# Three expert blocks to a turn and the first two output projections moved ahead, in a hybrid mixer and mixture-of-experts layer

### Which function is being tuned?

```python
h = _layer_norm(x) * (1.0 + sc1) + sh1
mix = _mixer(h, ...)            # concat([o_rec, o_att]) @ w_out
x = _layer_norm(ALPHA * x + gt1 * mix, ln1_g[l], ln1_b[l])
h = _layer_norm(x) * (1.0 + sc2) + sh2
ffn = _hier_moe(h, ...)         # top 2 of 32: silu(xb @ w1[e]) * (xb @ w3[e]) @ w2[e]
x = _layer_norm(ALPHA * x + gt2 * ffn, ln2_g[l], ln2_b[l])
```

### What does the change do?

Two things are changed.

Turns of three: the loops of GpSimd, ScalarE and VectorE over the blocks go three at a time, with three buffers for gathered rows and three for results (the third pair lies in space of small that is free by then). Gathers so run three blocks ahead, and a store has two more blocks before its buffer is wanted. The number of blocks is rounded up to a multiple of three, where it was rounded up to an even one.

Early projections: the gate gt1, which multiplied every tile of the output projection on VectorE, is folded into the weights w_out by eight GpSimd multiplications of 128x1024. The output projections of tiles 0 and 1 are placed between the small products of the last unit, the part that needs the last head last; ScalarE copies their results out of PSUM. The rows gt1, ln1_g, ln1_b and the first tile of x are loaded earlier. The two norms now share one form with two passes (subtract and gain, then scale and bias), in place of three passes in the first norm. Six tiles remain in the loop after the last unit, and their transposes and router products come a little later in TensorE's order. SyncE waits for six tiles in place of eight before it loads the next weights.

```diff
-            sp.wait_ge(mix_done, NT)
+            sp.wait_ge(mix_done, NT - EARLY)
...
+            pool.wait_ge(rows_in, 16 * 7)
+            arrived(pool, "wo0")
+            for i, s in enumerate((0, 3)):
+                if i:
+                    pool.wait_ge(piece_in[3], 16 * 8)
+                for m in range(4):
+                    w = slot(s)[:, m * D:(m + 1) * D]
+                    nc.gpsimd.tensor_tensor(w, w, gt1, ALU.mult).then_inc(wo_scaled, 1)
...
-            with pool.Fori(0, pairs) as j:
-                for s in range(2):
-                    pool.wait_ge(xT_ready, j * 2 + s + 1)
-                    nc.gpsimd.tensor_copy(pick[:, s:s + 1], slot_tok[:, bass.ds(j * 2 + s + 2, 1)]).then_inc(pick_ready, 1)
+            with pool.Fori(0, turns) as j:
+                for s in range(TURN):
+                    pool.wait_ge(xT_ready, j * TURN + s + 1)
+                    nc.gpsimd.tensor_copy(pick[:, s:s + 1], slot_tok[:, bass.ds(j * TURN + s + TURN, 1)]).then_inc(pick_ready, 1)
                     pool.wait_ge(pick_ready, picks)
                     pool.reg_add(picks, picks, 1)
                     gather(s)
...
+            def take_early(t):
+                for half in range(2):
+                    act.wait_ge(early_done, 2 * t + half + 1)
+                    nc.scalar.activation(x2[:, t, half * HALF:(half + 1) * HALF], bank(half), ACT.Copy).then_inc(early_out, 1)
...
-            def modulated_norm(t):
-
-                src, r = x2[:, t, :], rbuf[t % 2]
-                V.bn_stats(stats[:, 1, 0:6], src[:, 0:512])
-                link(V.bn_stats(stats[:, 1, 6:12], src[:, 512:1024]))
-                V.bn_aggr(mv[:, 1, :], stats[:, 1, :]).then_inc(var_ready, 1)
...
+            def gained_norm(src, between, dst, s, gain, bias):
+
+                V.bn_stats(stats[:, s, 0:6], src[:, 0:512])
+                link(V.bn_stats(stats[:, s, 6:12], src[:, 512:1024]))
+                V.bn_aggr(mv[:, s, :], stats[:, s, :]).then_inc(var_ready, 1)
                 n_norm[0] += 1
                 dve.wait_ge(var_ready, n_norm[0])
-                link(V.scalar_tensor_tensor(r, src, mv[:, 1, 0:1], sc2, ALU.subtract, ALU.mult))
+                link(V.scalar_tensor_tensor(between, src, mv[:, s, 0:1], gain, ALU.subtract, ALU.mult))
                 dve.wait_ge(rstd_ready, n_norm[0])
-                V.scalar_tensor_tensor(r, r, rstd[:, 1, :], sh2, ALU.mult, ALU.add).then_inc(n2_ready, 1)
+                return V.scalar_tensor_tensor(dst, between, rstd[:, s, :], bias, ALU.mult, ALU.add)
...
+                if t < EARLY:
+                    dve.wait_ge(early_out, 2 * t + 2)
+                else:
+                    dve.wait_ge(mix_done, t - EARLY + 1)
+                dve.wait_ge(xr_in[t % 2], 16 * (t // 2 + 2))
                 if t >= 2:
                     dve.wait_ge(n2_out[t % 2], 16 * (t // 2))
                     dve.wait_ge(t2_done, t - 1)
                 r = rbuf[t % 2]
-                V.tensor_tensor(r, bank(2 * (t % 2), 2), gt1, ALU.mult).then_inc(mix_read, 1)
+                V.scalar_tensor_tensor(r, xr[t % 2], ALPHA, x2[:, t, :] if t < EARLY else bank(2 * (t % 2), 2), ALU.mult, ALU.add).then_inc(mix_read, 1)
                 dve.wait_ge(mix_read, t + 1)
-                link(V.scalar_tensor_tensor(r, xr[t % 2], ALPHA, r, ALU.mult, ALU.add))
-                normalise(r, x2[:, t, :], 0)
-                link(V.tensor_tensor(x2[:, t, :], x2[:, t, :], g1, ALU.mult))
-                link(V.tensor_tensor(x2[:, t, :], x2[:, t, :], b1, ALU.add))
-                modulated_norm(t)
+                link(gained_norm(r, r, x2[:, t, :], 0, g1, b1))
+                if t == 0:
+                    dve.wait_ge(mod_in, 16 * 2)
+                gained_norm(x2[:, t, :], r, r, 1, sc2, sh2).then_inc(n2_ready, 1)
...
-                    dve.wait_ge(xg_in[1 - s], j * 16 + 16 + 16 * s)
-                    V.transpose(xT, xg[1 - s]).then_inc(xT_ready, 1)
-                    dve.wait_ge(y_done, j * 2 + s + 1)
+                    ahead = (s + 1) % TURN
+                    dve.wait_ge(xg_in[ahead], j * 16 + (16 if ahead else 32))
+                    V.transpose(xT, xg[ahead]).then_inc(xT_ready, 1)
+                    dve.wait_ge(y_done, j * TURN + s + 1)
                     dve.wait_ge(y_out[s], j * 16 + 16)
                     V.tensor_tensor(yo[s], bank(6)[:, 0:QW], gt2, ALU.mult).then_inc(y_scaled, 1)
...
+            wo = [slot(s).rearrange("p (m n) -> p m n", m=4) for s in (0, 3)]
+            EARLY_M = (0, 1, 2, 4, 5, 6, 7)
+            EARLY_AT = (3, 3, 3, 3, 2, 2, 0, 3, 3, 3, 3, 4)
+            early_steps = iter([(t, half, m) for t in range(EARLY) for half, m in
+                                [(0, m) for m in EARLY_M] + [(1, m) for m in EARLY_M] + [(0, 3), (1, 3)]])
+
+            def mix_step(t, half, m):
+                if m == EARLY_M[0] and t:
+                    pe.wait_ge(early_out, 2 * (t - 1) + half + 1)
+                if m == 4:
+                    pe.wait_ge(wo_scaled, 8)
+                if m == 3:
+                    pe.wait_ge(head_out, UNITS - 1)
+                step = M(bank(half), lhsT=mixT[:, m, t * P:(t + 1) * P], rhs=wo[m // 4][:, m % 4, half * HALF:(half + 1) * HALF],
+                         start=(m == EARLY_M[0]), stop=(m == 3))
+                if m == 3:
+                    step.then_inc(early_done, 1)
...
+                    if period == UNITS and part3 == 0:
+                        pe.wait_ge(wo_scaled, 4)
+                        z_free(Z_ALL)
+                        z_free(Z_ALL + 1)
...
+                            for _ in range(EARLY_AT[step]):
+                                t, half, m = next(early_steps)
+                                mix_step(t, half, m)
...
+            pe.wait_ge(early_out, 2 * EARLY)
+            for t in range(EARLY, NT):
+                if t >= EARLY + 2:
                     pe.wait_ge(mix_read, t - 1)
+                if t == NT // 2:
+                    pe.wait_ge(head_out, UNITS)
                 for half in range(2):
                     for m in range(8):
                         last = M(bank(2 * (t % 2) + half), lhsT=mixT[:, m, t * P:(t + 1) * P],
                                  rhs=wo[m // 4][:, m % 4, half * HALF:(half + 1) * HALF], start=(m == 0), stop=(m == 7))
-                    if half == 0 and t >= 2:
-                        route(t - 2)
+                    if half == 0:
+                        if t == 4:
+                            route(0)
+                            transpose_norm(1)
+                        if t == 6:
+                            route(3)
+                            transpose_norm(4)
+                        if t == 7:
+                            route(5)
                 last.then_inc(mix_done, 1)
-                if t:
-                    transpose_norm(t - 1)
+                if t == 3:
+                    transpose_norm(0)
+                if t == 4:
+                    route(1)
+                    transpose_norm(2)
+                if t == 5:
+                    route(2)
+                    transpose_norm(3)
+                if t == 6:
+                    route(4)
+                    transpose_norm(5)
+            transpose_norm(NT - 2)
```

More of the change, by code:

```diff
@@ L41 @@
 SETS = 4
+EARLY = 2
 MAX_BLOCKS = 2 * T // BLK + NE
 MAX_EXPERT = T // BLK
+TURN = 3
 AHEAD = [11, 10, 27, 22, 0, 20, 19, 2, 15, 5, 13, 7, 21, 18, 1, 23, 4, 25, 6, 12, 26, 3, 14, 8, 16, 9, 17, 24]
@@ L132, in block_kernel @@
         cut[0] = 0
[L133 to L139, removed]
+        b1, xr0, sc2, sh2, xr1, gt1, g1, h2T0, rbuf0, rbuf1, h2T1 = (part(D) for _ in range(11))
+        xr, rbuf, h2T = [xr0, xr1], [rbuf0, rbuf1], [h2T0, h2T1]
         cut[0] = tables0
@@ L180, in block_kernel @@
         rstd = bit(2, 1)
+        eps = bit(1)
+        spare = small[:, at[0]:at[0] + 2 * QW]
         lowc = bit(2, HEADS)
@@ L185, in block_kernel @@
         nbcols = bit(22)
-        norm, eps = bit(1), bit(1)
+        norm = bit(1)
         rel_src = bit(AH)
@@ L195, in block_kernel @@
         gpad, e8 = bit(NT, 8), bit(NT, 8)
+        assert at[0] >= 31 + 2 * QW
         gsel = bit(NT)
@@ L204, in block_kernel @@
         nmr = bit(2, 1)
+        xg.append(spare[:, 0:QW])
+        yo.append(spare[:, QW:])
         gidx = sb("gidx", [P, NT, 8], u32)
@@ L213, in block_kernel @@
         orderi = sb("orderi", [P, NE], i32)
-        paired = sb("paired", [P, 4], i32)
-        slot_tok = sb("slot_tok", [P, MAX_BLOCKS + 2], i32)
-        pick = sb("pick", [P, 2], i32)
+        turned = sb("turned", [P, 4], i32)
+        slot_tok = sb("slot_tok", [P, MAX_BLOCKS + TURN], i32)
+        pick = sb("pick", [P, TURN], i32)
         ps = ctx.enter_context(nc.psum_tensor("ps", [P, 8 * 512], f32))
@@ L255, in block_kernel @@
         mix_done, mix_read, xr_in, r_in, n2_ready, n2_out, t2_done, t2_evac, rt_done, rt_read = (
-            sem("mix_done"), sem("mix_read"), [sem("xr_in0"), sem("xr_in1")], sem("r_in"), sem("n2_ready"),
```

(118 more changed lines are left out.)

### Where does the old version spend its time?

How to read it: one execution, slowest core, us unless ns; L and a number is a source line. 1 busy time by engine, 2 the same in 40 slices (tenths; PEclk the granted TensorE clock), 3 DMA queues, 4 the chain that set the end, 5 groups by cost and what they waited for, 6 DMA issues and landing times.

```text
span 1430.7 us, 35792 instructions
## 1 busy us (share of the span) xinstructions
PE 1182.0 (83%) x15274; PEld 784.1 (55%) x15275; DVE 636.1 (44%) x1555; ACT 234.4 (16%) x467; POOL 134.7 (9%) x207
## 2 busy tenths in 40 slices
PE   5899999989999998799964888877765887687643
PEld 2435455535655555545544777766654776475421
DVE  4656466615556666368884222222220222122137
ACT  1200032223344444111210000000000000000012
POOL 0000100000000000000001111111110111011044
PEclk9998999989999998599977999999996999699777
DMA  9856500030000005223269699999999999999983
GB/s 323 316 185 235 210 25 1 1 118 0 1 1 1 0 1 177 72 90 108 88 265 404 249 368 369 349 336 339 349 354 364 357 342 353 360 362 356 362 308 126
DMA packets 101321, 308.47 MB, mean 216 GB/s; under 512 B 9035, under 2 KB 20459, under 8 KB 101149
## 3 DMA queue, kind: packets, MB, share of 16 engines
q1 hardware_dynamic: 74224, 255.86, 47.7%
q10 hardware_dynamic: 19292, 26.83, 5.3%
q0 software_dynamic: 7760, 25.18, 4.7%
HBM read 279.53 MB, written 28.33 MB: 215 GB/s over the span
## 4 chain that ended last, share of the span: by engine, by line
PE 48%; DMA 37%; DVE 9%; ACT 2%; issue 2%; SPq 1%; ACTq 1%; POOL 0%; DVEq 0%; POOLq 0%
DMA ring<-in_w 16%; PE ps L1309 14%; DMA area<-in_w 10%; PE ps L1516 8%; DMA hx<-in_w 8%; PE ps L1441 4%; PE ps L1557 3%; PE ps L1385 3%; PE ps L1568 2%; PE ps L1336 2%; PE ps L1275 2%; PE ps L1362 1%; PE ps L1444 1%; PE ps L1419 1%; SPq L358 1%
## 5 line engine op out<-in xcount | busy, mean ns | idle before, releaser
L1309 PE MATMUL ps<-hx,ring 128*128 128x512 f32 x544 | 261.4, 620 | 5.0 <-DVE hx L839 4.2
L1557 PE MATMUL ps<-ring,keep 128*32 128x128 f32 x5248 | 163.9, 285 | 26.5 <-DMA ring<-in_w 18.0
L1557 PEld LDWEIGHTS ps<-ring,keep 128*32 128x32 f32 x5248 | 154.4, 115 | 38.2 <-DMA ring<-in_w 20.5
L1309 PEld LDWEIGHTS ps<-hx,ring 128*128 128x128 f32 x544 | 100.9, 197 | 108.5 <-issue 107.6
L1184 DVE TENSOR_TENSOR area<-ps,area 128x256 f32<-128x256 f32 x78 | 33.1, 425 | 238.4 <-DMA y_d<-area 159.5
L1568 PE MATMUL ps<-ring,area 128*32 128x256 f32 x1312 | 85.7, 404 | 54.2 <-DVE area L1179 38.5
L1177 DVE TENSOR_TENSOR ones<-mean,ps 128x64 f32<-128x64 f32 x156 | 31.4, 201 | 219.4 <-PE ps L1557 184.7
L1516 PE MATMUL ps<-ring 128*128 128x512 f32 x256 | 115.6, 607 | 2.9 <-DVE ring L952 2.9
L1568 PE MATMUL ps<-area 128*32 128x256 f32 x1184 | 76.7, 399 | 46.9 <-DVE area L1179 35.5
L702 ACT ACTIVATE mean<-ps 128x128 f32<-128x128 f32 x78 | 21.6, 277 | 572.2 <-PE ps L1557 341.9
L1568 PEld LDWEIGHTS ps<-ring,area 128*32 128x32 f32 x1312 | 48.0, 115 | 82.5 <-issue 69.3
(11 more groups left out here) (264 smaller groups left out, 1375.9 us busy)
## 6 DMA issues: line engine op xcount, KB each, us to landing
ring<-in_w SPq DMA_DIRECT2D x48, 2048.0 KB, 14.0
area<-in_w SPq DMA_DIRECT2D x32, 2048.0 KB, 16.9
hx<-in_w SPq DMA_DIRECT2D x16, 2048.0 KB, 19.4
ring<-in_ada_w SPq DMA_DIRECT2D x12, 2048.0 KB, 9.9
ring<-in_w_in SPq DMA_DIRECT2D x5, 2048.0 KB, 9.1
y_d<-area ACTq DMA_DIRECT2D x78, 128.0 KB
y_d<-area POOLq DMA_DIRECT2D x8, 512.0 KB, 12.9
area<-in_x ACTq DMA_DIRECT2D x8, 512.0 KB, 4.2
```

Source lines behind the costliest of these rows:

```text
L1309: last = M(bank(z % 2), lhsT=stationary[:, k], rhs=hT[:, k, half * HALF:(half + 1) * HALF], start=(k == 0), stop=(k == KD - 1))
L1557: last = M(o[g * BLK:(g + 1) * BLK, 0:P], lhsT=xT[:, k * BLK:(k + 1) * BLK], rhs=W[:, k, g * P:(g + 1) * P], start=(k == 0), stop=(k == KD ...
```

### How long did it take before?

| | |
|---|---|
| median of 3 runs | 1433.48 us (1429.88 to 1434.01) |
| the profiled execution | 1432.55 us, span 1430.7 us, mean granted clock 0.918 |
| TensorE busy | 1182.0 us (83%) |
| VectorE busy | 636.1 us (44%) |
| ScalarE, GpSimd busy | 234.4 us (16%), 134.7 us (9%) |
| DMA | 308.47 MB, mean 216 GB/s |
| chain that ended last | PE 48%, DMA 37%, VectorE 9% |

### Faster or slower?

Faster: a run takes 0.97% less time than it did.

The changed kernel takes 1419.42 us (median of 5 runs, 1415.56 to 1423.01) against 1433.48 us (median of 5, 1429.88 to 1434.94). The ratio is 0.9903 with a 95% interval of 0.9887 to 0.9919: 14 us faster, half of what was forecast. The profiled execution after took 1415.56 us (span 1413.7 us), the fastest of its five, so differences between the two traces add up to 17 us.

What follows compares the result with a forecast made beforehand. TensorE was taken to bound the output projection and the DMA queues the expert stage. 1433.5 us minus 25 (early projections), minus 3 (norm), minus 1 (turns of three) gave about 1404 us, range 1393 to 1415.

Steps and rivals of the forecast that it cites:

- Which stretch is limited by what: TensorE busy without a gap in the output projection, 599 to 728 us; DMA queues the limit from 840 us, busy 0.94.
- Two tiles come out of the output projection: Early projections take the first two tiles, 30.73 us, out of the output projection ahead of the first expert block.
- The window grows by 4 to 7 us: Last unit's window of 40 us receives two tiles, giving TensorE some 42 us of work; it lengthens by 4 to 7 us.
- The fear that it stays at half: Last window: clock stays at half, two tiles cost 56 us, window ends 30 us later, total 1436 us; chance of slower 0.02.
- the sum: Whole kernel: 1433.5 minus 25 (early projections), minus 3 (norm), minus 1 (turns of three), about 1404 us.
- The norm behind the last tile: After the last output tile, VectorE's norm loses the gate's pass of 1.24 us and one more, some 3 us with waits.
- Turns of three, 0 to 4 us: Expert stage: removing VectorE's store waits, 159.5 us in 45 waits beside a busy DMA, gains 0 to 4 us.
- the net gain ahead of the experts: Before the first expert block: about 25 us from early projections and 3 us at the norm, so experts start about 28 us earlier.
- the 6 us in the sum: Growth of the last unit's window as subtracted from the 30.7 us of the two tiles, leaving about 25 us.

### Why half of the forecast gain came

The main cause of the measured outcome: the early projections give all of the gain, and give half of what was forecast because the work around them slowed down. With the early projections alone the kernel takes 1420.5 us against 1432.2 us before, and with turns of three alone 1432.7 us (ratio 1.0001, interval 0.9988 to 1.0013). The early projections take two tiles, 30.7 us, out of the output projection. In the two traces 8.0 us come back in the last unit's window, 4.4 us in the unit ahead of it, where GpSimd's multiplications hold up VectorE, and 5.5 us in the remaining six tiles, mostly in new waits of TensorE and a stretch at half clock. That leaves 12.8 us; 2.0 us in the last norm, the routing and the plan, and 2.2 us of small differences elsewhere, make the 17 us between the traces. The medians are 14 us apart.

**Which stretch is limited by what** was read rightly. The prediction said that TensorE bounds the output projection and the DMA queues bound the expert stage. From the first expert block to the end the traces took 655.8 us before and 654.4 us after, so whatever is won ahead of that block is kept, and little is won behind it.

**Two tiles come out of the output projection** was right for what it removes, 30.7 us, and wrong in what it took for granted: that the other six would run as they had. They took 104.0 us, where the eight less the first two had taken 98.5 us (129.2 minus 30.7). The first norm waited 4.00 us for ScalarE, which was issuing small loads; TensorE waited 1.42 us for a PSUM bank that VectorE had not read yet, and 1.78 us for a ScalarE copy placed behind the norm of the next tile. Behind the second wait its granted clock fell to 0.50 from 707 to 710 us, and the last half tile took 8.66 us where 6.88 us is usual. With GpSimd's last four multiplications left out both waits were there, but the clock stayed at 1.00, that half tile took 6.96 us and the six tiles 102.3 us. With two steps of TensorE's order moved (the first tile's transposes one tile earlier, one router product behind the last tile) the six tiles took 99.6 us; they then held one wait of 2.69 us, for the norm that ScalarE had delayed. That other kernel took 1418.0 us, which these runs can't tell from 1419.4.

**The window grows by 4 to 7 us**, said of the last unit's window into which the 32 early matmuls went, was right in mechanism and a little small: it grew by 8.0 us, from 39.2 to 47.2 us. TensorE's work in it was counted as 42 us and measured 42.0 us. The rest is idle time, 3.5 us of it at the start, where the first step waited until 567.10 us for both banks to be read. What that start alone costs, no run shows. With 20 of the 32 early matmuls left out the window took 37.1 us with TensorE busy 28.7 us, so the steps do lengthen it, though with few of them TensorE does not fill it. The clock stayed high, as said (0.96 in place of 0.55). The fear that it stays at half, so that the two tiles cost 56 us, the window ends 30 us later and the kernel takes 1436 us, did not come true. Its figures do not agree with each other either: 25.8 us of busy time and 56 us more are 42 us above the window's 40, and a window that ended 30 us later, with 30.7 us taken out, would have given about 1429 us.

**The eighth unit was not in the sum at all**, and this is the step that failed, together with the unchanged six tiles: the prediction put GpSimd's eight multiplications at nothing, without a reason. The first four, from 306 to 316 us, found VectorE idle; the last four run in the eighth unit, ahead of the window. The unit took 37.8 us in place of 33.4 us, and 37.8, 39.5 and 39.5 us in three other traces that hold the same multiplications. Without the last four it took 33.35 us, with as much GpSimd work again 45.7 us, and that last kernel took 1429.6 us in place of 1419.4. While GpSimd multiplies 128x1024, a VectorE operation of 128x256 with both operands in SBUF takes up to 2.57 us in place of 0.42; this befell three of four in the changed kernel. The Trainium skill says so in SBUF — State Buffer, section Who interferes with whom: a VectorE instruction with two SBUF inputs contends with a GpSimd instruction that reads SBUF, as an exclusive lock and not as shared bandwidth. This case's traces agree: a stretched VectorE operation lasts about as long as the GpSimd operation beside it (1.48 beside 1.5 us, 2.57 beside 2.5 us). The same section has it that with at most one SBUF input, outside the two-port modes, it does not contend; a multiplication with one operand in PSUM kept its 0.68 us in the middle of them.

The 39.5 us have a second part. Late in the unit TensorE waited 1.8 and 2.1 us for the stretched operations in each of the four traces. In two of them its granted clock stayed at 1.00 afterwards; in the other two it fell to 0.50 for about 3 us, and the four matmul records that follow took longer. Here the changed kernel, and the kernel with the early projections alone:

```profile
559.14 1.77 PE ps L1329 x4
...
558.09 3.21 PE ps L1327 x4
```

**The norm behind the last tile** was forecast as 3 us shorter and gave 2.0 us with the routing and the plan.

**Turns of three, 0 to 4 us**, was right: VectorE's waits for stores fell from 159.5 us to 40.5 us and its waits for TensorE grew, and with turns of three alone the time did not move.

The term that was mis-sized is thus the net gain ahead of the experts: forecast as 25 us plus 3 us, it measured 15.6 us in the traces (774.94 against 759.30 us). With the 4.4 us of the eighth unit and the 5.5 us in the six tiles it would have come to 25.5 us; most of the rest is the 2.0 us by which the window outgrew the 6 us in the sum, and the 1.0 us missing at the norm. About 3 us more separate the medians from the traces. Two stretches vary by the half clock behind TensorE's waits: the eighth unit between 37.8 and 39.5 us, and the six tiles between 102.3 and 105.6 us in the traces that keep TensorE's order. Whether that is the whole of the 3 us was not measured.

### What carries over to other kernels?

Work handed to an idle engine is free only if nothing that it shares is wanted. Before GpSimd gets a two-operand pass, look at what VectorE does in the same microseconds: if it combines two SBUF operands on the path that sets the time, its operations can each last as long as the GpSimd operation beside them.

When a piece is moved out of a bound stretch, price three places: where it goes (is that engine's work there still below the window?), what feeds it, and the order of the steps that stay. A wait that vanishes from an engine beside the bound is worth nothing: here 119 us of store waits, beside DMA queues busy 0.93 of the time, mostly turned into waits for TensorE. And a wait of TensorE can cost more than its length: at two places of these traces a stretch at granted clock 0.50 behind it added 1.7 us, in some kernels and not in others.

### What did the runs show that was not expected?

- Most VectorE operations with two SBUF operands last about one GpSimd operation: four in a row took 2.58, 2.57, 2.56 and 2.56 us beside multiplications of 128x1024, and five took 1.48 or 1.49 us beside 128x512. Beside smaller GpSimd operations a VectorE operation lost less. Not all are held: in the changed kernel one of four kept its 0.43 us.
- The cost varied between kernels with the same multiplications: their eighth unit took 37.8, 37.8, 39.5 and 39.5 us, and 33.35 or 33.36 us in the three that had none of the last four. VectorE's stretched operations took the same time in all four; the 1.7 us are TensorE's granted clock, which fell to 0.50 for about 3 us behind its waits in two of them.
- One small load of ScalarE took 4.09 us to issue, after which came a root for which VectorE had waited 4.00 us: a queue of small loads ahead of a short operation can cost more than the operation. The kernel before had two such issues, of 4.77 and 4.34 us, but its loads were all issued by 613.1 us, and its first root came at 620.37 us. The changed kernel issues its loads from 613.68 us on and has the first root to take at 616.6 us.
